# Memory tokens in the buffer of x, two more raw slots, and another order of pieces and steps, in a hybrid decoder layer on 8 cores

**Profiler page.** One profiled execution on the slowest core, in us unless ns is written; L12 is line 12 of the kernel. 1 busy time (PEld: TensorE's weight loads), 2 busy tenths in 40 slices (PEclk: granted clock), 3 DMA queues, 4 the chain that ended last, 5 costly groups with the idle time before them and its releaser, 6 DMA issues.

```text
span 267.1 us, 4504 instructions; the slowest of 8 cores (262.3 to 267.1 us)
## 1 busy us (share of the span) xinstructions
PE 224.9 (84%) x1882; PEld 131.0 (49%) x1882; DVE 61.9 (23%) x130; ACT 57.5 (22%) x137; POOL 32.5 (12%) x82
## 2 busy tenths in 40 slices
PE   4799967779896999967799999987799998679664
PEld 2366733334433434424476866674576765236411
DVE  1440010044700027044018521137101001032100
ACT  3612000034100046034043111464030003220000
POOL 7305000044690000000014000000000000000000
PEclk9999999999999999997689959999999999999985
DMA  6999999999999999999999707999999999999970
GB/s 121 303 316 339 335 328 331 321 335 323 315 330 330 330 339 337 339 325 322 331 321 329 271 3 220 293 301 345 333 341 347 339 347 308 321 346 342 334 280 30
DMA packets 21260, 80.81 MB, mean 303 GB/s; under 512 B 2960, under 2 KB 7400, under 8 KB 16121
## 3 DMA queue, kind: packets, MB, share of 16 engines
q1 hardware_dynamic: 21241, 80.53, 92.0%
HBM read 80.39 MB, written 0.13 MB: 301 GB/s over the span
## 4 chain that ended last, share of the span: by engine, by line
DMA 50%; PE 42%; SPq 3%; DVE 2%; ACT 2%; issue 1%; DVEq 0%
DMA raw<-in_w_mem_kv 14%; PE ps L692 8%; DMA raw<-in_w_in 7%; DMA masks<-in_masks 7%; DMA raw<-in_w_cmp_k 7%; DMA raw<-in_w_out 6%; PE ps L723 5%; PE ps L712 5%; DMA raw<-in_w_branch 5%; PE ps L728 4%; DMA loga<-in_nsa_k_norm 3%; PE ps L734 3%; PE ps L645 2%; PE ps L901 2%; PE ps L924 2%; PE ps L1004 1%
## 5 line engine op out<-in xcount | busy, mean ns | idle before, releaser
L692 PE MATMUL ps<-raw,xo 128*32 128x256 f32 x512 | 37.3, 405 | 9.1 <-DMA raw<-in_w_in 9.1
L728 PE MATMUL ps<-xt,raw 128*128 128x256 f32 x128 | 29.5, 384 | 2.5 <-DMA raw<-in_w_mem_kv 2.4
L723 PE MATMUL ps<-raw,xt 128*128 128x512 f32 x64 | 29.2, 602 | 1.3 <-DMA raw<-in_w_in 1.2
L728 PEld LDWEIGHTS ps<-xt,raw 128*128 128x128 f32 x128 | 23.7, 190 | 8.9 <-issue 6.0
L692 PEld LDWEIGHTS ps<-raw,xo 128*32 128x32 f32 x512 | 13.1, 113 | 27.2 <-issue 12.1
L723 PEld LDWEIGHTS ps<-raw,xt 128*128 128x128 f32 x64 | 11.6, 189 | 15.6 <-issue 15.6
L718 PE MATMUL ps<-raw,xt 128*128 128x512 f32 x32 | 14.6, 600 | 2.8 <-DMA raw<-in_w_in 2.8
L712 PE MATMUL ps<-xt,raw 128*128 128x256 f32 x64 | 16.0, 392 | 0.0
L1034 ACT ACT_TABLE_LOAD x6 | 7.7, 1283 | 29.8 <-PE ps L704 19.1
L712 PEld LDWEIGHTS ps<-xt,raw 128*128 128x128 f32 x64 | 11.5, 189 | 2.8 <-issue 1.6
L1652 POOL TENSOR_TENSOR share_b<-share_c,vect 64x480 f32<-64x480 f32 x8 | 11.1, 1388 | 6.1 <-ACT share_c L1102 5.5
(11 more groups left out here) (256 smaller groups left out, 270.8 us busy)
## 6 DMA issues: line engine op xcount, KB each, us to landing
raw<-in_w_in SPq DMA_DIRECT2D x16, 1024.0 KB, 17.7
raw<-in_w_in SPq DMA_DIRECT2D x28, 512.0 KB, 18.5
raw<-in_w_branch SPq DMA_DIRECT2D x24, 512.0 KB, 13.7
raw<-in_w_in SPq DMA_DIRECT2D x8, 1048.0 KB, 19.0
raw<-in_w_in SPq DMA_DIRECT2D x8, 1032.0 KB, 18.0
raw<-in_w_mem_kv SPq DMA_DIRECT2D x8, 1024.0 KB, 19.5
raw<-in_w_out SPq DMA_DIRECT2D x8, 512.0 KB, 13.1
raw<-in_w_cmp_k SPq DMA_DIRECT2D x4, 512.0 KB, 17.2
```

The costliest lines, as they stand in the source:

```text
L692: ins = pe.matmul(bank[j * TO:(j + 1) * TO, 0:OC], st, w[:, c + j * OC:c + (j + 1) * OC], start=first, stop=last, skip_group_check=True)
L723: ins = pe.matmul(tall_bank(6 * t + b), xt[:, s, t * P:(t + 1) * P], w[:, b * NCOL:(b + 1) * NCOL], start=first, stop=last)
L728: ins = pe.matmul(o, w[:, m * P:(m + 1) * P], xt[:, s, :], start=first and m % 2 == 0, stop=last, skip_group_check=True)
```

**Timings so far.**

- time, median of 2 runs: 272.09 us (268.81 to 275.38)
- profiled execution: 268.91 us
- its span, slowest core: 267.1 us (cores 262.3 to 267.1)
- PE busy: 224.9 us, 84%
- DVE, ACT, POOL busy: 61.9, 57.5, 32.5 us
- HBM read: 80.39 MB, 301 GB/s over the span
- chain that ended last: DMA 50%, PE 42%

**Reference program.**

```python
def hybrid_layer(x, mem, positions, ...):          # S = 256, D = 1024, mem 256 x 1024, all float32
    xn = rms_norm(x, norm_gain)
    proj = xn @ w_in                               # 1024 x 11,840 columns, split by SPLITS
    ...
    # a: gated linear attention (4 heads, dk 128, dv 256)
    log_a = jax.nn.log_sigmoid(gla_lr @ w_gla_alpha + b_gla_alpha) / GLA_TAU
    o = gla_chunked(q, k, v, log_a)
    y_a = rms_norm(o, gla_out_norm) * jax.nn.silu(gla_gate)
    # b: sparse attention (16 heads, 4 kv heads): compressed, selected and window branches
    kc = nsa_compress(k_c, pe_cmp_k, w_cmp_k1, w_cmp_k2)
    vc = nsa_compress(kv[:, :, 1], pe_cmp_v, w_cmp_v1, w_cmp_v2)
    o = nsa_attention(q, kc, vc, k_s, kv[:, :, 3], k_w, kv[:, :, 5], gates)
    y_b = o * jax.nn.silu(nsa_gate)
    # m: attention to the memory tokens (4 heads of 256)
    memn = rms_norm(mem, mem_norm_gain)
    mk, mv = split(memn @ w_mem_kv)
    o = memory_attention(rms_norm(mem_q), rms_norm(mk), mv)
    y_m = o * jax.nn.silu(mem_gate)
    # merge
    z = jnp.einsum('bscw,cwd->bscd', stack([y_a, y_b, y_m]), w_branch)
    mixed = jnp.sum(jax.nn.sigmoid(merge) * z, axis=2)
    return x + mixed @ w_out
```

**Change tried.** The tokens of mem are loaded into `xtok`, and `memx` is gone. The load therefore waits for both parts of `mixed.a`. Its 8 KB per partition go to two more raw slots (19). The order of the pieces changes: mg and mga now come ahead of mgb and mgm, cmp1 ahead of cmp0, and za stands among the mk pieces where zb stood. The steps are placed anew on every engine: `mixed.a` now follows `pv.3` by one piece, and `mt_turn` comes behind `yb_turn`.

```diff
--- before.py
+++ after.py
@@ -61,19 +61,19 @@
 BESIDE_OF = {"mk": "mv", "gg": "nq", "ng": "mq", "mg": "mga", "mgb": "mgm"}
 FOLLOWERS = tuple(BESIDE_OF.values())
 
-RAW_SLOTS = 17
+RAW_SLOTS = 19
 SLOT = 1072
 
 STREAM = """
-    gqk*8 ng*3 mq*1 ng*1 mq*1 ng*1 mq*1 kv0*1 ng*1 mq*1 kv0*1 ng*1 mq*1 ng*1 kv0*1 mq*2 kv0*1 mq*1 gg*2 nq*1 gg*1 nq*1
-    gg*1 nq*1 kv12*1 gg*1 kv12*1 nq*1 gg*1 nq*1 gg*1 kv12*2 nq*1 gg*1 nq*1 kv12*1 nq*1 mgb*1 kv12*1 mgb*2 mgm*1 kv12*1
-    mgb*1 mgm*1 mgb*1 mgm*1 kv12*1 mgb*1 mgm*1 mgb*1 mgm*1 mgb*1 mgm*3 cmp0*1 mg*1 cmp0*1 mga*1 mg*1 cmp0*1 mga*1 mg*1
-    mga*1 mg*1 mga*1 cmp0*1 mg*1 cmp1*1 mga*1 mg*1 cmp1*1 mga*1 mg*1 mga*1 cmp1*1 mg*1 mga*1 cmp1*1 gv*7 mk*2 gv*1 mk*1
-    zb*1 mk*1 zb*1 mk*1 zb*1 mk*1 zb*1 mk*1 zb*1 mk*1 zb*3 za*8 mv*8 zm*8 out*8
+    gqk*5 ng*1 gqk*3 ng*1 mq*1 ng*1 mq*1 ng*1 kv0*1 mq*1 ng*1 kv0*1 mq*1 ng*1 mq*1 ng*1 kv0*1 mq*1 ng*1 kv0*1 mq*2 gg*3
+    nq*1 gg*1 nq*1 gg*1 kv12*2 nq*1 gg*1 kv12*1 nq*1 kv12*1 gg*1 nq*1 gg*1 nq*2 kv12*1 nq*1 kv12*1 mg*1 mga*1 kv12*1
+    mg*1 mga*1 kv12*1 mg*1 mga*1 mg*1 mga*1 mg*1 mga*1 mg*1 cmp1*2 mga*1 mg*1 cmp1*1 mga*1 cmp1*1 mg*1 cmp0*1 mga*1
+    mgb*2 cmp0*1 mgm*1 cmp0*2 mgb*1 mgm*1 mgb*1 mgm*1 mgb*1 mgm*1 mgb*1 mgm*1 mgb*1 mgm*1 mgb*1 mgm*2 gv*8 mk*3 za*3
+    mk*1 za*1 mk*3 za*1 mk*1 za*3 zb*8 mv*8 zm*8 out*8
 """
 
 
-LOADS = {"x0": 0, "x1": 0, "rope": 4, "mask": 28, "alpha": 6, "w2": 34, "mem": 93}
+LOADS = {"x0": 0, "x1": 0, "rope": 5, "mask": 54, "alpha": 18, "w2": 56, "mem": 97}
 
 
 def read_stream(text):
@@ -95,32 +95,32 @@
 
 ORDER = {
     "pe": """
-        xt_turn.0 xt_turn.1 xt_turn.2 xt_turn.3 *1 spread *9 gq_turn *16 ng_turn *4 vc_turn.0 mq_turn vc_turn.1
-        k_turn.kv0.0 *3 k_turn.kv0.1 *15 alpha.0 alpha.1 *4 q_turn *19 decay.0 decay.1 decay.2 decay.3 k_turn.kv12.0
-        k_turn.kv12.1 *2 s.0 s.1 own_att.0 *1 own_att.1 p_turn.0 s.2 att pv.0 p_turn.1 s.3 pv.1 p_turn.2 *2 pv.2
-        p_turn.3 *2 pv.3 *4 cmp_turn.0 *3 kc *2 cs *5 mixed.a.0 mixed.a.1 cmp_turn.1 cs_turn *2 mt_turn.0 vc mt_turn.1
-        o_cmp mt_turn.2 mt_turn.3 *3 yb_turn *6 ya_turn *15 mk_sum.0 *2 mk_sum.1 *1 ms *2 mp_turn *1 mixed.m.0 mixed.m.1
+        xt_turn.0 xt_turn.1 xt_turn.2 xt_turn.3 *1 spread *11 gq_turn *14 ng_turn *2 vc_turn.0 vc_turn.1 *2 mq_turn *1
+        k_turn.kv0.0 k_turn.kv0.1 *17 alpha.0 alpha.1 *4 q_turn *16 decay.0 decay.1 decay.2 decay.3 k_turn.kv12.0
+        k_turn.kv12.1 *2 s.0 own_att.0 s.1 *1 own_att.1 cmp_turn.1 *3 att p_turn.0 s.2 pv.0 p_turn.1 s.3 pv.1 p_turn.2
+        vc *2 pv.2 p_turn.3 *2 pv.3 *1 mixed.a.0 mixed.a.1 cmp_turn.0 *4 kc *2 cs *6 cs_turn *1 o_cmp *6 yb_turn *2
+        mt_turn.0 mt_turn.1 ya_turn mt_turn.2 mt_turn.3 *18 mk_sum.0 *2 mk_sum.1 *1 ms *2 mp_turn *1 mixed.m.0 mixed.m.1
         *8 ym_turn *8 acc_turn *8 out_turn
 """,
     "act": """
-        x_stat.0 x_stat.1 xt_out.0 xt_out.2 sincos gk_out gq_out gates_exp gate_exp.ng square.kv0.0 mq_rstd rstd.kv0.0
-        square.kv0.1 vc_turned.0 rstd.kv0.1 vc_turned.1 gate_exp.gg lr_out alpha_log.0 square.q alpha_log.1 rstd.q
-        q_turned square.kv12.0 rstd.kv12.0 square.kv12.1 gate_exp.mgb gate_exp.mgm rstd.kv12.1 decay_exp.0 decay_exp.1
-        decay_exp.2 decay_exp.3 k_turned.0 k_turned.1 s_exp.0 s_exp.1 s_exp.2 s_exp.3 cmp_out.0 cmp_gelu.0 cs_exp
-        gate_exp.mg mem_rstd cmp_out.1 gate_exp.mga cmp_gelu.1 mt_out.0 mt_out.2 go_rstd mk_copy mk_square.0 mk_square.1
+        x_stat.0 x_stat.1 xt_out.0 xt_out.2 sincos gk_out gq_out gates_exp gate_exp.ng square.kv0.0 square.kv0.1 mq_rstd
+        rstd.kv0.0 vc_turned.0 vc_turned.1 rstd.kv0.1 gate_exp.gg lr_out square.q alpha_log.0 rstd.q alpha_log.1
+        q_turned square.kv12.0 rstd.kv12.0 square.kv12.1 rstd.kv12.1 decay_exp.0 decay_exp.1 decay_exp.2 decay_exp.3
+        k_turned.0 k_turned.1 cmp_out.1 s_exp.0 gate_exp.mg s_exp.1 cmp_gelu.1 gate_exp.mga s_exp.2 s_exp.3 cmp_out.0
+        cmp_gelu.0 cs_exp gate_exp.mgb gate_exp.mgm mem_rstd go_rstd mt_out.0 mt_out.2 mk_copy mk_square.0 mk_square.1
         mk_rstd.0 mk_rstd.1 ms_exp ym_out acc_out out_copy
 """,
     "dve": """
-        x_norm.0 x_norm.1 xt_out.1 xt_out.3 spread_out angles gk_low gq_low gk_own gate_out.ng ng_out rope.kv0.0
-        mq_scale finish.kv0.0 rope.kv0.1 mq_out finish.kv0.1 k_low.0 k_low.1 gate_out.gg alpha_min.0 alpha_min.1
-        log_decay.0 rope.q finish.q log_decay.1 own_decay rope.kv12.0 finish.kv12.0 rope.kv12.1 finish.kv12.1 past_k
-        s_max.0 s_max.1 own_take.0 own_take.1 p_turned.0 s_max.2 att_out p_turned.1 s_max.3 p_turned.2 p_turned.3 kc_out
-        cs_max cs_sum gate_out.mg mixed_gain.a.0 mem_norm.0 mem_norm.1 mixed_gain.a.1 cs_turned vc_out mt_out.1 o_out
-        mt_out.3 yb_out go_out ya_out mk_low ms_max mp_turned mix.a mix.b mixed_gain.m.0 mixed_gain.m.1 mo_out mix.m
+        x_norm.0 x_norm.1 xt_out.1 xt_out.3 spread_out angles gk_low gq_low gate_out.ng ng_out rope.kv0.0 rope.kv0.1
+        mq_scale finish.kv0.0 finish.kv0.1 mq_out k_low.0 k_low.1 gate_out.gg gk_own alpha_min.0 rope.q alpha_min.1
+        finish.q log_decay.0 log_decay.1 own_decay rope.kv12.0 finish.kv12.0 rope.kv12.1 finish.kv12.1 past_k s_max.0
+        own_take.0 s_max.1 own_take.1 gate_out.mg att_out p_turned.0 s_max.2 p_turned.1 s_max.3 p_turned.2 vc_out
+        p_turned.3 mixed_gain.a.0 mixed_gain.a.1 kc_out cs_max cs_sum cs_turned o_out mem_norm.0 mem_norm.1 yb_out
+        go_out mt_out.1 ya_out mt_out.3 mk_low mix.a ms_max mp_turned mix.b mixed_gain.m.0 mixed_gain.m.1 mo_out mix.m
         final
 """,
     "pool": """
-        rope_tables past_table level_table causal_table cmp_blocks.1 cmp_blocks.0 level_k level_q
+        rope_tables cmp_blocks.1 cmp_blocks.0 past_table level_table causal_table level_k level_q
 """,
 }
 
@@ -266,7 +266,6 @@
 
 
         xtok = sb("xtok", [P, NT, D])
-        memx = sb("memx", [P, NT, D])
         share_c = sb("share_c", [P, 2048])
         ct = share_c[:, :].rearrange("p (b g s) -> p b g s", b=2, g=NKV)
         mkt = share_c[:, :].rearrange("p (h c s) -> p h c s", h=MH, c=2)
@@ -607,7 +606,9 @@
                 sp.dma_start(pick[:, :], io["pick"]).then_inc(alpha_in, 16)
 
             def mem_load():
-                sp.dma_start(memx[:, :, :], io["mem"][0].rearrange("(t p) n -> p t n", p=P)).then_inc(mem_in, 16)
+                for j in range(2):
+                    sp.wait_ge(mixed_done.sem, mixed_done.of("a", j))
+                sp.dma_start(xtok[:, :, :], io["mem"][0].rearrange("(t p) n -> p t n", p=P)).then_inc(mem_in, 16)
 
             loads = {"x0": lambda: x_load(0), "x1": lambda: x_load(1), "rope": rope_load, "mask": mask_load,
                      "w2": w2_load, "alpha": alpha_load, "mem": mem_load}
@@ -956,7 +957,7 @@
                 for t in range(NT):
                     pe.wait_ge(mem_norm_done.sem, mem_norm_done.of(t))
                 ring_free("mt_turn", g)
-                turn(ring("mt_turn", g), [memx[:, t, (2 * g + k) * P:(2 * g + k + 1) * P]
+                turn(ring("mt_turn", g), [xtok[:, t, (2 * g + k) * P:(2 * g + k + 1) * P]
                                           for k in range(2) for t in range(NT)]).then_inc(mt_turn_done.sem, 1)
 
             def mk_sum(i):
@@ -996,7 +997,7 @@
 
                 done = att_out_done if c == "a" else mp_turned_done
                 pe.wait_ge(done.sem, done.of())
-                tokens, weights_ = (xtok, at_) if c == "a" else (memx, mprobs_t)
+                tokens, weights_ = xtok, at_ if c == "a" else mprobs_t
                 ring_free("mixed", c, j)
                 for kk in range(4):
                     k = 4 * j + kk
@@ -1181,7 +1182,7 @@
                 for t in range(NT):
                     act.wait_ge(vc_turn_done.sem, vc_turn_done.of(t))
                 for t in range(NT):
-                    settled(f(scratch, memx[:, t, :], ACT.Square, accum_out=ssx[:, 2 + t:3 + t]))
+                    settled(f(scratch, xtok[:, t, :], ACT.Square, accum_out=ssx[:, 2 + t:3 + t]))
                 rsqrt(rsx[:, 2:4], ssx[:, 2:4], D).then_inc(mem_rstd_done.sem, 1)
 
             def mt_out(g):
@@ -1517,7 +1518,7 @@
 
             def mem_norm(t):
                 dve.wait_ge(mem_rstd_done.sem, mem_rstd_done.of())
-                ts(memx[:, t, :], memx[:, t, :], rsx[:, 2 + t:3 + t], None, ALU.mult).then_inc(mem_norm_done.sem, 1)
+                ts(xtok[:, t, :], xtok[:, t, :], rsx[:, 2 + t:3 + t], None, ALU.mult).then_inc(mem_norm_done.sem, 1)
 
             def mt_out(g):
                 dve.wait_ge(mt_turn_done.sem, mt_turn_done.of(g))
```

**Outcome.** Faster: a run takes 1.9% less time than it did.

| | before | after |
|---|---|---|
| median of the comparison | 268.82 us (10 runs, 268.0 to 275.38) | 266.78 us (11 runs, 261.73 to 270.2) |
| profiled execution, its span | 268.91, 267.1 us | 266.21, 264.3 us |
| mean span of the 8 cores in it | 264.6 us | 260.6 us |

The ratio is 0.981, 95% interval 0.976 to 0.987: 5.0 us less (1.86% of 268.8). The medians above are over all runs, while this ratio and most times and ratios further down leave out runs in which one die was slowed or the time was over 1.5% above the kernel's fastest, the profiled ones of the changed kernel and of the one with 18 slots among them. The ratio rests on 4 of the 11 runs of the changed kernel; by the medians of all runs it would be 0.992, 2.0 us less. So the size of the gain is less certain than its interval says, and a second profile of the changed kernel, from another chip, is used beside the first.

A forecast was written before the change was run, and what follows sets the result against it. The prediction took the weight stream to bound the kernel where the change acts. A hole of 6.5 us in place of 9.6 us gains about 3 us: from 268.9 us to 266 us, range 261 to 271 us.

The forecast's parts named there:

- Bound by the weight stream except for one hole: DMA engines nearly full from 100 to 260 us except about 150 to 165 us; what is cut there shortens the end.
- The slots are worth 2 x 512 KB, 3.1 us: In the load queue, the two new raw slots hold 2 x 512 KB more, 3.1 us of weight stream.
- The order frees slots earlier in the attention: Among the attention steps, the new order puts 11 pieces, not 7, which frees raw slots earlier; no separate time given.
- The mem load waits for mixed.a and stops the queue: Pieces behind the mem load wait until mixed.a ends at 168 us: 5 us hole plus about 2 us refill, 6.5 us.
- Slots alone would leave 3 to 6 us of hole: In the stream's hole, put at 9.6 us before, the added slots by themselves would leave 3 to 6 us.
- The later memory keys come long after mem has landed: Behind the attention, the memory keys come long after the mem tokens have landed, and the tail stays the same.
- The way to the other side: Attention runs longer at low clock, mixed.a.1 ends near 176 us, hole 14 us, 274 us; slower by over 2%: chance 0.10.

**Why the forecast time held, and which of its steps did not.**

The prediction was a gain of 3 us, 266 us, from a hole in the weight stream that shrinks. The hole is the time between about 150 and 175 us in which the load queue waits and the DMA engines have little or nothing to move. The time came out at 266.78 us as the median of all runs, 2.0 us less. The ratio of the two kernels was 0.981 (0.976 to 0.987), a gain of 5.0 us. The forecast lies between the two, but it was in part luck: the hole did not shrink in the way that was forecast.

**The main cause.** The gain comes from the two more slots, by way of a shorter hole. With 19 slots the mean hole of the eight cores was 3.0 and 2.6 us in two profiles. It was 6.8 us before, and with the changed kernel cut to 17 and 18 slots it was 5.7 and 6.8 us. The hole also depends on when the PE comes out of the stretch in which it finishes no piece, so the fair comparison takes cores on which that happens at the same moment, between 157.0 and 159.3 us. There the mean hole was 2.9 us with 19 slots, 6.4 us with 17 and 8.4 us with 18. The times go with it: 0.981 and 0.985 of before with 19 slots, 1.013 and 1.003 with 17 and 18. The 3.8 us cut from the mean hole in the first profile is close to the 4 us by which the mean span of the cores fell (264.6 to 260.6 us).

**"Bound by the weight stream except for one hole" held.** The DMA share from 180 us to the end is full before and after, the hole is the only place behind 100 us where the stream stood still, and what is cut there comes off the end.

**"The slots are worth 2 x 512 KB, 3.1 us" was too small, by the packing.** Pairs need two neighbouring slots. When the PE enters the stretch from att to p_turn.2, the queue may have issued three pieces more with 19 slots than with 17 or 18 in the new order. That is 1.5 MB, 4.7 us at 335 GB/s, and with 19 the queue goes on with the first piece behind the stretch, not the third or fourth. In the traces the last six pair loads of mgb take 12.2 and 11.5 us with 19 slots, and 30.5 and 29.8 us with 17 and 18 on low-clock cores.

**"The order frees slots earlier in the attention" was wrong.** The prediction counted 11 pieces for 7 among the attention steps. None of them lies in the stretch that matters: on core 0 the PE frees no slot from 146.5 to 161.3 us, which is 14.8 us, against 12 us before. The new order with 17 slots and mem in a buffer of its own took 273.3 us against 270.7 us of before, with the same mean hole of 6.8 us. What the order does is to make the shared buffer bearable: the PE first needs the tokens of mem 21 pieces behind `mixed.a`, and no longer 2. With the old order, 19 slots and the mem load ahead of piece 104, the hole was 0.8 us, but the late mem tokens held up the PE for 17.1 us on core 0, the stream lost 19.8 us after that, and the kernel took 284.6 us. The new order with the load ahead of the same piece took 276.0 us.

**"The mem load waits for mixed.a and stops the queue" was the right mechanism, but its size was luck.** The estimate let the 97 pieces ahead of the load pass without a wait for slots until 163 us, and put the whole hole of 6.5 us down to the wait for `mixed.a`, which was to end at 168 us (its own terms, 5 and 2 us, add up to 7). On core 0 `mixed.a` ended at 172.5 us, the queue waited 5.5 us for it, and the hole was 7.2 us (10.0 before). But only 2.6 us of it lie around that wait. The other 4.6 us were lost ahead of it, while the queue waited for raw slots, 14.8 us at the longest. A term that the prediction put at nothing made up for one that it put too high. Nor is this core typical, since it ran the attention at the lower clock. On a core at full clock in the same execution the mem load went out at 164.1 us and the hole was 0.4 us. In the mean of the cores, 1.9 of 3.0 us are lost around the wait for `mixed.a` (2.2 of 2.6 us in the other profile), so it, and no longer the slots, makes most of the hole that is left.

**"Slots alone would leave 3 to 6 us of hole"** had no sum behind it: 9.6 less 3.1 us is 6.5. With 19 slots, what is lost apart from the wait of the mem load was 1.1 and 0.4 us in the mean of the cores, and 4.6 us on core 0.

**"The later memory keys come long after mem has landed" held by little.** The tokens were normalized at 184.6 to 186.0 us and the PE waited 0.35 us for them, at 186.2. They landed 6.9 us after issue, when the queue had run nearly dry. With the load seven pieces later in the stream the PE waited 14.2 us for the tokens on the slowest core, and the kernel took 276 us. The Trainium skill, in "DMA: Bandwidth & Descriptors", section "Queues, rings and completion order", says that on each DMA engine a ring's descriptors are consumed in the order in which they were put there. By that, a load pays for all that is queued ahead of it. The traces agree in part: 6.9 us behind a nearly dry queue and 13.9 us behind a fuller one. But in the kernel before, the load took 15.3 us, although the queue had sent nothing from 141.6 to 159.4 us and only 2.1 MB had been issued ahead of the load, which with its own 1 MB makes 9.4 us at 335 GB/s. What the rest went to is open.

**The way to the other side** (the attention at the low clock for longer, a hole of 14 us) did not come: half of the cores ran 140 to 180 us at a mean clock of 0.83 to 0.87, but the hole was 7.2 us at most. With 17 and 18 slots single cores reached 12.4 and 13.2 us.

**What to carry to other kernels.**

In a prefetch ring, count what the loader may have issued at the start of the consumer's longest stretch that frees nothing, slot by slot, and not the mean size of the ring. Where loads need neighbouring slots the same count shows whether one slot more brings nothing (18 here) or three pieces (19). A load that shares a buffer has two limits, its last reader and its first user. In a queue that issues in order, too early it stops the stream (about 2 us here), and too late its user waits: seven pieces later cost about 10 us here. The places between were not tried. And when cores differ, compare those that reach the stage at the same moment before giving a difference to the change.

**What the runs showed of the hardware.**

The granted clock fell in the middle of the attention on about half of the cores while the PE stayed busy. On cores 4 and 5 of the changed kernel the PE was busy for 40.00 of 40 us at a mean clock of 0.83. On core 0 it was busy for 39.46 us at 0.83, and the same four matmuls took 2.07 us where core 1 took 1.13 us, which is the step between 1.2 and 2.4 GHz. On both cores it was the same program and the same steps. On core 0 the fall came when small matmuls (128x32 and 64x256, from att and the scores) had replaced the pieces, and the stretch took 5.7 us longer than on core 1. What in the instructions brings it on was not tested.

The clock is the largest difference between cores with a hole and cores without one, but not the only one. Core 3 of the changed kernel kept the full clock and left the stretch in the same 9.1 us as core 1, but entered it 5.3 us later, and its hole was 3.2 us. Which cores lose the clock changes from profile to profile. With the old order all 16 cores of two profiles lost it for a time (mean clock 0.79 to 0.91 from 140 to 180 us); with the new order 22 of 48 cores in six profiles kept it at 0.96 or more. So the order seems to matter for the clock too, though by itself it brought no time.

The Trainium skill, in "TensorE: Matmul & The Clock Gate", Part 1, says that the low level is the default and that activity releases it. The traces show both levels, but here the fall came on cores whose PE was busy all the time.
